# Block products of sums in the feed-forward input of a float32 decoder layer: seven in place of eight, for two pairs of K tiles per group

**Trace summary.** The page is one execution under the profiler, slowest core; times in us unless marked ns, Lnnn a source line. Parts: engine busy times, 40 slices in busy tenths (PEclk is TensorE's granted clock), DMA queues, the critical chain, the costliest instruction groups (busy, mean ns, idle before and its releaser), DMA issues.

```text
span 2134.1 us, 23529 instructions
## 1 busy us (share of the span) xinstructions
PE 2123.1 (99%) x9477; PEld 1762.4 (83%) x9477; DVE 1459.8 (68%) x1755; ACT 964.6 (45%) x1090; POOL 89.9 (4%) x42
## 2 busy tenths in 40 slices
PE   9999999999999999999999999999999999999998
PEld 7888888888888888888888888888888888888887
DVE  6776667666474677898888884687776667664544
ACT  6444444444344444444554444445444444443433
POOL 2000000000000000004300220000000000000000
PEclk9999999999999999999999999999999999999999
DMA  7666666665556666755556554566666666655564
GB/s 257 208 195 191 195 192 194 196 193 192 195 189 196 186 201 204 221 183 192 191 190 198 166 177 159 188 206 199 196 192 193 195 190 196 193 194 194 193 193 147
DMA packets 160401, 412.65 MB, mean 193 GB/s; under 512 B 12716, under 2 KB 14628, under 8 KB 160164
## 3 DMA queue, kind: packets, MB, share of 16 engines
q1 hardware_dynamic: 81728, 210.00, 31.7%
q10 hardware_dynamic: 78564, 201.15, 31.0%
HBM read 409.01 MB, written 2.10 MB: 193 GB/s over the span
## 4 chain that ended last, share of the span: by engine, by line
PE 99%; ACT 0%; DMA 0%; DVE 0%; SPq 0%; issue 0%; ACTq 0%; DVEq 0%
PE ps L1196 97%; PE ps L1223 1%; DMA raw<-in_w_ffn_in 0%; PE ps L1364 0%; DVE h L1125 0%; ACT scratch L657 0%; PE ps L1210 0%; SPq L310 0%; DVE ms_part L1140 0%; ACT w_hi L379 0%; DVE xT_lo L710 0%; ACT xT_hi L390 0%; ACT h L679 0%; SPq L295 0%; ACT h L681 0%
## 5 line engine op out<-in xcount | busy, mean ns | idle before, releaser
L702 DVE TENSOR_TENSOR w_lo<-raw,w_hi 128x1024 fp32r<-128x1024 f32 x734 | 908.4, 1246 | 564.9 <-ACT w_hi L379 558.1
L379 ACT ACTIVATE w_hi<-raw 128x1024 fp32r<-128x1024 f32 x767 | 806.0, 1061 | 979.9 <-PE ps L1196 908.5
L1196 PE MATMUL ps<-w_hi,xT_hi 128*128 128x512 f32 x1848 | 494.5, 389 | 0.1
L1196 PE MATMUL ps<-w_hi,xT_lo 128*128 128x512 f32 x1848 | 493.9, 389 | 0.0
L1196 PE MATMUL ps<-w_lo,xT_hi 128*128 128x512 f32 x1848 | 493.9, 389 | 0.0
L1196 PEld LDWEIGHTS ps<-w_hi,xT_lo 128*128 128x128 f32 x1848 | 347.0, 188 | 72.1
L1196 PEld LDWEIGHTS ps<-w_lo,xT_hi 128*128 128x128 f32 x1848 | 347.0, 188 | 71.9
L1196 PEld LDWEIGHTS ps<-w_hi,xT_hi 128*128 128x128 f32 x1848 | 346.7, 188 | 72.2 <-DVE xT_lo L710 0.5
L762 DVE STREAM_TRANSPOSE ps<-stage 32x256 f32<-32x256 f32 (+1 forms) x464 | 241.5, 520 | 8.6
L1196 PE MATMUL ps<-w_hi,hidT_hi 128*128 128x512 f32 x700 | 188.5, 389 | 0.0
L1196 PE MATMUL ps<-w_hi,hidT_lo 128*128 128x512 f32 x700 | 188.5, 389 | 0.0
(11 more groups left out here) (144 smaller groups left out, 909.6 us busy)
## 6 DMA issues: line engine op xcount, KB each, us to landing
raw<-in_w_ffn_in SPq DMA_DIRECT2D x178, 512.0 KB, 4.7
raw<-in_w_ffn_in ACTq DMA_DIRECT2D x173, 512.0 KB, 4.6
raw<-in_w_ffn_out SPq DMA_DIRECT2D x88, 512.0 KB, 4.5
raw<-in_w_ffn_out ACTq DMA_DIRECT2D x88, 512.0 KB, 4.5
raw<-in_w_mix_in SPq DMA_DIRECT2D x40, 512.0 KB, 4.0
raw<-in_w_mix_in ACTq DMA_DIRECT2D x40, 512.0 KB, 4.1
raw<-in_w_mix_out SPq DMA_DIRECT2D x16, 512.0 KB, 4.6
raw<-in_w_mix_out ACTq DMA_DIRECT2D x16, 512.0 KB, 4.5
```

The lines of the kernel that those rows point to most:

```text
L379: nc.scalar.activation(w_hi[:, u % RING, :], raw[:, u % RAW, :], ACT.Copy).then_inc(hi_ready, 1)
L702: nc.vector.tensor_tensor(w_lo[:, u % RAW, :], raw[:, u % RAW, :], w_hi[:, u % RING, :].bitcast(F32), ALU.subtract).then_inc(lo_ready, 1)
L1196: ins = nc.tensor.matmul(bank(s, t * GW + b * BLK, BLK), xs[:, k, t * P:(t + 1) * P], ws_[:, (unit0 + k) % (RING if ws_ is w_hi else RAW), ...
```

**Timings so far.**

| what | value |
|---|---|
| time, median of 3 runs (lowest to highest) | 2135.93 us (2135.56 to 2137.14) |
| span of the profiled execution | 2134.1 us |
| TensorE busy, matmuls | 2123.1 us (99%), 9477 |
| VectorE busy | 1459.8 us (68%) |
| ScalarE busy | 964.6 us (45%) |
| GpSimd busy | 89.9 us (4%) |
| chain that ended last, by engine | PE 99% |
| weight traffic | 409.01 MB read, 193 GB/s over the span |

**Reference program.**

```python
def _rmsnorm(x, g):
    x32 = x.astype(jnp.float32)
    y = x32 * lax.rsqrt(jnp.mean(x32 * x32, axis=-1, keepdims=True) + EPS)
    return (y * g.astype(jnp.float32)).astype(x.dtype)

def _swiglu(x, w_in, w_out):
    gate, up = jnp.split(x @ w_in, 2, axis=-1)
    return (jax.nn.silu(gate) * up) @ w_out
...
def reference(x, mem, g_ffn1, w_ffn1_in, w_ffn1_out, ...):
    h = x
    for l in range(DEPTH):                                # DEPTH = 1
        h = h + 0.5 * _swiglu(_rmsnorm(h, g_ffn1[l]), w_ffn1_in[l], w_ffn1_out[l])
        z = _rmsnorm(h, g_mix[l]) @ w_mix_in[l]
        gate_b, gate_c, h_c, u, v = jnp.split(z, splits, axis=-1)
        y_conv = gate_b * _causal_dwconv(gate_c * h_c, conv_w[l], conv_b[l])
        y_gm = _spatial_gating(u, v, g_gm_v[l], w_spatial[l], b_spatial[l])
        h = h + jnp.concatenate([y_conv, y_gm], axis=-1) @ w_mix_out[l]
        h = h + _cross_attention(_rmsnorm(h, g_xattn[l]), _rmsnorm(mem, g_mem[l]),
                                 w_xq[l], w_xk[l], w_xv[l], w_xo[l])
        h = h + 0.5 * _swiglu(_rmsnorm(h, g_ffn2[l]), w_ffn2_in[l], w_ffn2_out[l])
    return _rmsnorm(h, g_final)
```

**Modification.** In groups 1 to 10 of both feed-forward input products, the K tiles 5 and 6, and 10 and 11, are multiplied as a pair. Such a pair is a product of 2 x 2 blocks (token tile by K tile, K tile by gate or up half); its eight block products are replaced by seven products of sums of blocks (a Strassen-Winograd form). The sums of the x blocks are built once per feed-forward, those of the weight blocks in VectorE for each pair, and each sum is again split into a high part (ScalarE) and a low part (VectorE). Four of the products gather in the other PSUM set over both pairs of a group; VectorE combines them in SBUF at the end of the group (parts_of) and adds them to the group's sums in the next one (add_parts). Of the first unit of a pair only the gate half is still split directly. GpSimd makes the low parts of five units of each of these groups. The hidden activations are now transposed into SBUF rather than into PSUM, and split from there in one instruction each.

```diff
+WIN = (5, 10)
+NW = len(WIN)
+POOLED = (4, 8, 9, 13, 15)
...
+    pool_ffn = {f: [UNIT0[f"ffn{f}_in{g}"] + k for g in range(1, FG) for k in POOLED] for f in (1, 2)}
+    pool_units = sorted(pool_units + pool_ffn[1] + pool_ffn[2])
...
+    halved = {UNIT0[f"ffn{f}_in{g}"] + k for f in (1, 2) for g in range(1, FG) for k in WIN}
...
+    hid = put("hid", [P, TOK, BLK], F32, at=at_stage)
...
+    xs_hi = put("xs_hi", [P, NW, 4, P], F32R)
+    at_xs = place["at"]
+    xs_lo = put("xs_lo", [P, NW, 4, P], F32R)
+    xs_nat = put("xs_nat", [P, NW, 4, P], F32, at=at_xs)
+    t2_hi = put("t2_hi", [P, 2, BLK], F32R)
+    at_t2 = place["at"]
+    t2_lo = put("t2_lo", [P, 2, BLK], F32R)
+    t2_sum = put("t2_sum", [P, 2, BLK], F32, at=at_t2)
     extra = lane(place["at"], LANE)
+    part = put("part", [P, 2 * TOK, BLK], F32, at=extra)
...
+    hidT_nat = put("hidT_nat", [P, KF, SEQ], F32, at=big + KF * KB)
+    t1_hi = put("t1_hi", [P, 2, BLK], F32R, at=big + (KF - 4) * KB)
+    t1_lo = put("t1_lo", [P, 2, BLK], F32R, at=big + (2 * KF - 4) * KB)
+    t1_sum = put("t1_sum", [P, 2, BLK], F32, at=big + (2 * KF - 4) * KB)
...
-                    nc.scalar.activation(w_hi[:, u % RING, :], raw[:, u % RAW, :], ACT.Copy).then_inc(hi_ready, 1)
+                    c1 = BLK if u in halved else GW
+                    nc.scalar.activation(w_hi[:, u % RING, 0:c1], raw[:, u % RAW, 0:c1], ACT.Copy).then_inc(hi_ready, 1)
...
+            def hi_sums(n):
+                act.wait_ge(t_sum, 4 * n + 2)
+                nc.scalar.activation(t1_hi[:, :, :], t1_sum[:, :, :], ACT.Copy).then_inc(t_hi, 1)
+                act.wait_ge(t_sum, 4 * n + 4)
+                nc.scalar.activation(t2_hi[:, :, :], t2_sum[:, :, :], ACT.Copy).then_inc(t_hi, 1)
+            def hi_hidden(f, g):
+                act.wait_ge(hid_turned, (f - 1) * FG + g + 1)
+                nc.scalar.activation(hidT_hi[:, 4 * g:4 * g + 4, :], hidT_nat[:, 4 * g:4 * g + 4, :],
+                                     ACT.Copy).then_inc(hid_hi, 1)
 
...
             def ffn_in(f, norm):
+                for g in range(1, FG):
+                    u = UNIT0[f"ffn{f}_in{g}"]
+                    n = NW * nth(f, g)
+                    hi_units(u, 0, 4)
+                    silu(f, g - 1)
+                    hi_units(u, 4, 5)
+                    if g == 1:
+                        act.wait_ge(xs_built, 4 * NW * f)
+                        nc.scalar.activation(xs_hi[:, :, :, :], xs_nat[:, :, :, :], ACT.Copy).then_inc(xs_rounded, 1)
+                    hi_units(u, 5, WIN[0] + 2)
+                    hi_sums(n)
+                    hi_units(u, WIN[0] + 2, WIN[1])
+                    hi_hidden(f, g - 1)
+                    hi_units(u, WIN[1], WIN[1] + 2)
+                    hi_sums(n + 1)
+                    hi_units(u, WIN[1] + 2, KD - 2)
+                    act.wait_ge(t_used, n + NW)
+                    nc.scalar.activation(part[:, 0, :], bank(1 - SET[f"ffn{f}_in{g}"], 0, BLK),
+                                         ACT.Copy).then_inc(m1_copied, 1)
+                    hi_units(u, KD - 2, KD)
...
+                    c1 = BLK if u in halved else GW
+                    nc.vector.tensor_tensor(w_lo[:, u % RAW, 0:c1], raw[:, u % RAW, 0:c1],
+                                            w_hi[:, u % RING, 0:c1].bitcast(F32), ALU.subtract).then_inc(lo_ready, 1)
...
+            def build_sums():
+                for i, k in enumerate(WIN):
+                    x = part[:, i, :].rearrange("p (k t) -> p k t", k=2)
+                    chain(nc.vector.tensor_tensor(x, xT_hi[:, k:k + 2, :].bitcast(F32), xT_lo[:, k:k + 2, :].bitcast(F32),
+                                                  ALU.add))
+                for i in range(NW):
+                    x = part[:, i, :].rearrange("p (k t) -> p k t", k=2)
+                    a11, a21, a12, a22 = x[:, 0, 0:P], x[:, 0, P:SEQ], x[:, 1, 0:P], x[:, 1, P:SEQ]
+                    nc.vector.tensor_tensor(xs_nat[:, i, 0, :], a21, a22, ALU.subtract).then_inc(xs_built, 1)
+                    nc.vector.tensor_tensor(xs_nat[:, i, 1, :], a11, a21, ALU.subtract).then_inc(xs_built, 1)
+                return x
+            def build_rest(f):
+                dve.wait_ge(xs_built, 4 * NW * (f - 1) + 2 * NW)
+                for i in range(NW):
+                    x = part[:, i, :].rearrange("p (k t) -> p k t", k=2)
+                    nc.vector.tensor_tensor(xs_nat[:, i, 2, :], x[:, 0, 0:P], xs_nat[:, i, 0, :],
+                                            ALU.subtract).then_inc(xs_built, 1)
+                dve.wait_ge(xs_built, 4 * NW * (f - 1) + 3 * NW)
+                for i in range(NW):
+                    x = part[:, i, :].rearrange("p (k t) -> p k t", k=2)
+                    nc.vector.tensor_tensor(xs_nat[:, i, 3, :], x[:, 1, 0:P], xs_nat[:, i, 2, :],
+                                            ALU.subtract).then_inc(xs_built, 1)
+            def weight_sums(n, a):
+                b = a + 1
+                dve.wait_ge(raw_loaded[a % RAW], 16 * (a // RAW + 1))
+                dve.wait_ge(raw_loaded[b % RAW], 16 * (b // RAW + 1))
+                if n > 0:
+                    dve.wait_ge(t_used, n)
+                ra, rb = raw[:, a % RAW, :], raw[:, b % RAW, :]
+                nc.vector.tensor_tensor(t1_sum[:, 0, :], ra[:, 0:BLK], ra[:, BLK:GW], ALU.add).then_inc(t_sum, 1)
+                nc.vector.tensor_tensor(t1_sum[:, 1, :], ra[:, BLK:GW], rb[:, BLK:GW], ALU.add).then_inc(t_sum, 1)
+                dve.wait_ge(t_sum, 4 * n + 1)
+                nc.vector.tensor_tensor(t2_sum[:, 0, :], t1_sum[:, 0, :], rb[:, BLK:GW], ALU.add).then_inc(t_sum, 1)
+                dve.wait_ge(t_sum, 4 * n + 3)
+                nc.vector.tensor_tensor(t2_sum[:, 1, :], t2_sum[:, 0, :], rb[:, 0:BLK], ALU.add).then_inc(t_sum, 1)
+            def lo_sums(n):
+                dve.wait_ge(t_hi, 2 * n + 1)
+                nc.vector.tensor_tensor(t1_lo[:, :, :], t1_sum[:, :, :], t1_hi[:, :, :].bitcast(F32),
+                                        ALU.subtract).then_inc(t_lo, 1)
+                dve.wait_ge(t_hi, 2 * n + 2)
+                nc.vector.tensor_tensor(t2_lo[:, :, :], t2_sum[:, :, :], t2_hi[:, :, :].bitcast(F32),
+                                        ALU.subtract).then_inc(t_lo, 1)
+            def parts_of(f, g):
+                o = 1 - SET[f"ffn{f}_in{g}"]
+                dve.wait_ge(t_used, NW * (nth(f, g) + 1))
+                dve.wait_ge(m1_copied, nth(f, g) + 1)
+                q = part[:, 3, :]
+                chain(nc.vector.tensor_tensor(q, bank(o, BLK, BLK), part[:, 0, :], ALU.subtract))
+                nc.vector.tensor_tensor(part[:, 2, :], bank(o, GW + BLK, BLK), q, ALU.subtract).then_inc(part_step, 1)
+                nc.vector.tensor_tensor(part[:, 1, :], bank(o, GW, BLK), q, ALU.add).then_inc(part_step, 1)
+                dve.wait_ge(part_step, 2 * (nth(f, g) + 1))
+                nc.vector.tensor_tensor(q, bank(o, GW, BLK), part[:, 2, :], ALU.subtract).then_inc(m_cleared, 1)
+            def add_parts(f, g):
+                first = f"ffn{f}_in{g}"
+                dve.wait_ge(unit_used, done(first))
+                dve.wait_ge(m_cleared, nth(f, g) + 1)
+                for t in range(TOK):
+                    both = part[:, 2 * t:2 * t + 2, :].rearrange("p b n -> p (b n)")
+                    nc.vector.tensor_tensor(both, bank(SET[first], t * GW, GW), both, ALU.add).then_inc(c_summed, 1)
+            def turn_hidden(f, g, n0, n1):
+                dve.wait_ge(staged, STAGED[f"ffn{f}_in{g}"] + TOK)
+                turn_sbuf(hidT_nat[:, 4 * g:4 * g + 4, :], hid[:, :, :], hid_turned, n0, n1)
+            def lo_hidden(f, g):
+                dve.wait_ge(hid_hi, (f - 1) * FG + g + 1)
+                nc.vector.tensor_tensor(hidT_lo[:, 4 * g:4 * g + 4, :], hidT_nat[:, 4 * g:4 * g + 4, :],
+                                        hidT_hi[:, 4 * g:4 * g + 4, :].bitcast(F32), ALU.subtract).then_inc(hid_lo, 1)
 
...
             def ffn_in(f):
+                for g in range(1, FG):
+                    u = UNIT0[f"ffn{f}_in{g}"]
+                    n = NW * nth(f, g)
+                    lo_units(u, 0, 3)
+                    if g == 1:
+                        build_sums()
+                        build_rest(f)
+                    else:
+                        add_parts(f, g - 1)
+                    lo_units(u, 3, 5)
+                    weight_sums(n, u + WIN[0])
+                    gate(f, g - 1)
+                    if g == 1:
+                        dve.wait_ge(xs_rounded, f)
+                        nc.vector.tensor_tensor(xs_lo[:, :, :, :], xs_nat[:, :, :, :], xs_hi[:, :, :, :].bitcast(F32),
+                                                ALU.subtract).then_inc(xs_ready, 1)
+                    dve.wait_ge(t_sum, 4 * n + 4)
+                    lo_units(u, 5, WIN[0] + 2)
+                    lo_sums(n)
+                    turn_hidden(f, g - 1, 0, 4)
+                    lo_units(u, WIN[0] + 2, WIN[0] + 3)
```

(146 more changed lines are left out.)

25 lines of the change are left out of this document (7 added, 18 removed).

**Forecast.** TensorE was taken to bound the kernel; 120 fewer matmuls (26.9 us) alone give 2109.0 us, and stalls of some 4 us in all, more in first groups, lead to 2113 us, between 2107.5 and 2131.

**Effect.** New time over old: 1.0085, so slower.

The changed kernel takes 2155.61 us (median of 4 runs, 2151.58 to 2155.97) against 2136.53 us (median of 4) before: 1.0085 times as long, with a 95% interval of 1.0071 to 1.0099. It is slower by 19 us, where 23 us less was forecast.

A forecast was written before the change was run, and what follows sets the result against it.

The forecast's parts named there:

- The gain: On TensorE's path: 3 of 24 matmuls go from each of 40 pairs, 120 x 0.224 = 26.9 us, giving 2109.0 us.
- the price of GpSimd: On VectorE beside GpSimd: about 0.4 us lost per GpSimd instruction, 2.1 us for the five of a group.
- its undisturbed 1.2 us: On VectorE in each group: the low part of the hidden tile was counted at 1.2 us.
- The sum of VectorE's work: VectorE per feed-forward group: its instructions plus GpSimd's slowing sum to 40.2 us of 41.7, 96% busy.
- The half microsecond of slack: Second pair of a group: its low parts come within about half a microsecond of when TensorE wants them.
- 0.2 us per group: TensorE's stall in most groups: about 0.2 us each, some 4 us in all.
- The alternative that the forecast priced: GpSimd slows VectorE by 1 us per instruction: about 44 us per group, about 2156 us; slower overall had chance 0.11.
- The first groups: First group of each feed-forward, which also builds the sums of x: more stall than 0.2 us, no size given.

**Why the prediction was wrong.**

**The main cause.** In every feed-forward group with pairs, GpSimd's low parts blocked VectorE, by 4.4 us in the mean: an instruction of VectorE with two SBUF inputs that meets a GpSimd one waits until that one ends. The costliest such place was the subtraction for the low part of the hidden tile, 3.42 us in place of 1.22 in every group. Behind it in VectorE's order stands the low part of the thirteenth unit; it came 1.2 us late, and TensorE waited. A group took 43.83 us against 42.16 us of matmuls and 43.5 us before. With GpSimd left only the two low parts that fall beside VectorE's transposes, and nothing else changed, the hidden tile's subtraction took 1.22 us, the group 42.16 us and the kernel 2118.1 us; with only the other three on GpSimd the kernel took 2177.6 us. That shows the blocking by these three as the cause; the share of the hidden tile's alone was not measured.

**The gain was sized rightly.** The forecast took 120 matmuls off the path at 0.224 us, 26.9 us. At the 0.2268 us of an undisturbed stretch they are 27.2 us, and with the two well-placed GpSimd instructions the steady groups were just that much shorter.

**The step that failed is the price of GpSimd.** The forecast took 0.4 us of VectorE time per GpSimd instruction, 2.1 us per group, from the mean of 36 low parts in a stretch of the kernel before (1374 ns against 1224; it counted 13 GpSimd instructions there, the timeline has 12). Measured were 4.4 us per group in the mean (2.9 to 7.0), about 0.9 us each, and of these 2.2 us stood at one place, right in front of a low part that could bear only about 1 us. In the stretch of the kernel before, most GpSimd instructions ran beside transposes, which aren't blocked, or beside subtractions with one input in PSUM, which aren't either: four of those in a row took 2.48 us from 1185.94 us on, no more than their usual 0.68 us each, though a GpSimd instruction ran until 1186.66. In the changed kernel 13 or more of each of the four instructions that combine the parts, one input in PSUM, ran beside GpSimd, none above 0.70 us. The mean over a stretch spread a cost of up to 2.2 us per encounter over instructions that had none. The timeline of the kernel before already showed single encounters. Here are two low parts on VectorE, 2.2 us over their usual 2.36, and GpSimd beside them:

```profile
1239.95 4.55 DVE L702 TENSOR_TENSOR w_lo<-raw,w_hi 128x1024 fp32r<-128x1024 f32 x2
```

```profile
1240.95 2.48 POOL L356 TENSOR_TENSOR w_lo<-raw,w_hi 128x1024 fp32r<-128x1024 f32 x1 [4.02 <-ACT w_hi L379]
```

The hidden tile's subtraction was not of this kind in the kernel before, where it read PSUM (682 ns for each half). The change moved it to SBUF, and the forecast gave it its undisturbed 1.2 us.

The Trainium skill states the rule: its page "SBUF — State Buffer", section "Who interferes with whom", says that a VectorE instruction with two SBUF inputs contends with a GpSimd instruction that reads SBUF, by an exclusive lock in which the one that issues first holds the port for its whole instruction, and that with at most one SBUF input outside the two-port modes it doesn't. The traces agree on which instructions are blocked and that a whole instruction is waited for: the hidden tile's subtraction ended 1.08 us after GpSimd's.

**The sum of VectorE's work.** The forecast had 40.2 us of VectorE per group, 2.1 of it for GpSimd. Measured were 40.0 us in the mean, which looks right and is luck: its own work was 35.6 us and not 38.1 (back to back, a subtraction of 1024 columns starts 1.14 us after the last, not 1.22), and the blocked time was 4.4 and not 2.1. The total was not the limit either, since VectorE had gaps of 0.6 to 4.8 us in sum in each of these groups. What TensorE waited for was the stretch without a gap from the first weight sum to the low part of the thirteenth unit. A wait for a weight load in front of that sum (0.5 to 2.6 us) was missing from the forecast. It did not set the time by itself: that wait and the blocked time of the sum add up to 2.7 to 3.0 us in every steady group, because the sums can't go on before GpSimd's low part of the fifth unit ends.

**The half microsecond of slack** that the forecast read from the order of the instructions in the second pair was about right: the low parts of that pair's sums ended 0.4 us before TensorE began on them, and those of its split halves just in time. The forecast named the risk and then gave it 0.2 us per group. A chain with that little slack and an uncertain term of several us in front of it deserved a far larger chance of slower. The alternative that the forecast priced, 1 us per GpSimd instruction and about 2156 us, gives the measured time. Its reasoning, a VectorE that needs 43.2 us of a group, was not what the traces show, so that it came so close is partly luck.

**The first groups** were forecast to lose "more" and lost 8.5 and 8.0 us each beyond 42.16: both low parts of the first sums met GpSimd instructions, 3.42 and 3.36 us, TensorE stood for 3.8 us, and its granted clock then fell. VectorE at that place:

```profile
69.17 3.42 DVE L949 TENSOR_TENSOR t_lo<-t_sum,t_hi 128x1024 fp32r<-128x1024 f32 x1
72.51 3.36 DVE L952 TENSOR_TENSOR t_lo<-t_sum,t_hi 128x1024 fp32r<-128x1024 f32 x1
```

**The balance.** The two first groups cost 16.6 us beyond their matmuls. The other 18 cost about 1.66 us each, 29.9 us. Together that is 46.5 us; less the 27.2 us saved it is 19.3 us, against 19.9 us between the two profiled spans. The last 0.6 us are not assigned.

**What the pairs are worth.** Of the 27.2 us, 18.2 us were realised with two low parts on GpSimd, and 2.9 us with none there (43.0 us per group). Making the late low part before the one of the hidden tile, with all five on GpSimd, gave 2141.6 us: order alone did not cure it. Three things were not tried: a kernel with both the better order and two on GpSimd, one in which only the low part that meets the hidden tile leaves GpSimd, and one that leaves the hidden tile in PSUM.

**What to carry to other kernels.**

Before work is moved to GpSimd to relieve VectorE, look in the timeline at what VectorE does at each moment in which GpSimd would run: beside transposes or instructions with a PSUM operand the help is real, beside a two-input SBUF instruction it can cost VectorE more (up to 2.2 us) than the work taken away (1.14 us). Price contention per encounter, never by a mean over a stretch. And do not compare the helper engine's total with the other engine's time. Here VectorE busy for 39.5 us of a group of 42.16 (two low parts on GpSimd) cost nothing, while 40.0 of 43.8 (five there) came with 1.7 us lost per group. Follow instead the stretch that it works through without a gap, from the event that starts it to the deadline at its end.

**What the runs showed of the hardware.**

Where GpSimd and a two-input instruction of VectorE meet, one waits for the whole of the other; they do not both run slower. In the kernel whose sums have only 32 columns, such a sum took 1.85 us beside a GpSimd instruction and 0.19 us in the next pair of the same group. VectorE, then GpSimd:

```profile
318.05 1.85 DVE L941 TENSOR_TENSOR t_sum<-raw 128x32 f32<-128x32 f32 x1 [1.25 <-issue]
332.07 0.19 DVE L941 TENSOR_TENSOR t_sum<-raw 128x32 f32<-128x32 f32 x1
```

```profile
317.46 2.40 POOL L394 TENSOR_TENSOR w_lo<-raw,w_hi 128x1024 fp32r<-128x1024 f32 x1 [9.94 <-ACT w_hi L419]
```

GpSimd ends at 319.86 us, the sum at 319.90. The same GpSimd subtraction took 2.40 us alone and 2.6 us where it had to wait for the end of a VectorE instruction already running.

They need not take turns. In the changed kernel, two GpSimd subtractions beside two low parts of sums, VectorE first:

```profile
336.01 1.22 DVE L949 TENSOR_TENSOR t_lo<-t_sum,t_hi 128x1024 fp32r<-128x1024 f32 x1
337.14 1.22 DVE L952 TENSOR_TENSOR t_lo<-t_sum,t_hi 128x1024 fp32r<-128x1024 f32 x1
```

```profile
336.10 7.86 POOL L394 TENSOR_TENSOR w_lo<-raw,w_hi 128x1024 fp32r<-128x1024 f32 x2 [5.55 <-ACT w_hi L419]
```

VectorE's second instruction started a microsecond after GpSimd's and was not held; the first of the two GpSimd subtractions took 4.52 us by the profile. Why GpSimd got in between two VectorE instructions at 309.99 us and not here is open.

TensorE's granted clock fell for a few microseconds after the 3.8 us stall of each first group. The windows of the changed kernel, first during the stall and then right behind it (the third number from the end is the clock):

```profile
72.00:76.00 4.00, 0.16 (x2) 0.08 (x1) 4.00 (x3) 0.00 (x0) 2.79 (x1) 1.00 0.73 252
76.00:80.00 4.00, 4.00 (x11) 3.18 (x12) 3.89 (x8) 0.00 (x0) 0.00 (x0) 0.58 0.00 0
```

The mean of 0.58 in 76 to 80 us is mostly the lower level of 1.2 GHz; matmuls there start later than at the usual pitch by 1.7 us in sum. The stalls of 1.2 us in the other groups left the clock at 1.00. The length of a stall alone doesn't tell: with no low part on GpSimd the clock also fell after a stall of 2.5 us (0.50 from 79.7 to 83.1 us), and with two there it stayed at 1.00 through one of 2.7 us. The Trainium skill, page "TensorE: Matmul & The Clock Gate", section "What's actually happening", names an idle array as what lowers the clock; the trace agrees for the stall of 3.8 us.
